# Moving the last slice of the up product ahead of the down product in a mixture-of-experts loop

### What is the reference?

```python
def expert_block(args):
    xblk, e = args
    h = xblk @ w1[e] + b1[e]            # 1024 -> 2048
    g, u = jnp.split(h, 2, axis=-1)
    g = jnp.minimum(g, SWIGLU_LIMIT)
    u = jnp.clip(u, -SWIGLU_LIMIT, SWIGLU_LIMIT)
    act = g * jax.nn.sigmoid(SWIGLU_ALPHA * g) * (u + 1.0)
    return act @ w2[e] + b2[e]          # 1024 -> 1024
...
y = jnp.zeros((N, D), yb.dtype).at[row_tok].add(yb * row_w[:, None].astype(yb.dtype))
```

### What does the change do?

Slice 7 of a block's up product is computed right behind slice 6, ahead of the down product of the block before; until now it came behind that down product.

```diff
@@ -1440,9 +1440,8 @@
                         up_bias(n, b)
                         up(n, b, now, range(4, 6))
                         before = weights_of(i * 2 + m)
-                        up(n, b, now, range(6, 7))
+                        up(n, b, now, range(6, 8))
                         down(i * 2 + m, m, before)
-                        up(n, b, now, range(7, 8))
             down(n_iters * 2, 0, weights_of(n_iters * 2))
```

### What did one profiled run look like?

One profiled execution on the slowest core, in us unless ns is written; L12 is line 12 of the kernel. 1 busy time (PEld: TensorE's weight loads), 2 busy tenths in 40 slices (PEclk: granted clock), 3 DMA queues, 4 the chain that ended last, 5 costly groups with the idle time before them and its releaser, 6 DMA issues.

```text
span 2912.8 us, 62643 instructions
## 1 busy us (share of the span) xinstructions
PE 2580.4 (89%) x22912; PEld 1102.3 (38%) x22913; DVE 1415.4 (49%) x2629; ACT 356.3 (12%) x910; POOL 646.9 (22%) x639
## 2 busy tenths in 40 slices
PE   8999999999989488799999989899899979997754
PEld 4644556544435223233333333233333323332212
DVE  4331456310143346466666656466556636664334
ACT  2000455300002100000000000000000000000002
POOL 0000000000001323234333323233333323332112
PEclk9999899999999699899999989999999989999877
DMA  4110000400054595911555465933885675569994
GB/s 137 58 43 0 8 8 1 152 22 29 0 183 123 154 352 201 353 24 24 196 195 195 147 242 193 364 100 120 315 300 199 249 262 180 195 240 387 388 376 137
DMA packets 166116, 499.13 MB, mean 171 GB/s; under 512 B 46273, under 2 KB 82497, under 8 KB 133057
## 3 DMA queue, kind: packets, MB, share of 16 engines
q1 hardware_dynamic: 108288, 459.90, 41.3%
q0 software_dynamic: 29168, 38.39, 7.2%
q10 hardware_dynamic: 28608, 0.19, 0.5%
HBM read 466.57 MB, written 32.15 MB: 171 GB/s over the span
## 4 chain that ended last, share of the span: by engine, by line
PE 45%; DMA 22%; issue 2%; DVE 1%; SPq 1%; DVEq 0%; ACT 0%; POOL 0%; ACTq 0%; POOLq 0%
PE xbank L1396 25%; PE xbank L1419 14%; DMA reg_r<-in_w 12%; DMA w_hi<-in_w 9%; PE xbank L1364 3%; PE xbank L1406 1%; PE xbank L1350 1%; PE xbank L1413 0%; SPq L991 0%; DVE reg_h L1326 0%; DMA stage<-xn_rows,idxg 0%; DMA w_hi<-in_b 0%; DVE reg_r L1296 0%; DMA reg_h<-acc_rows 0%; SPq L982 0%
## 5 line engine op out<-in xcount | busy, mean ns | idle before, releaser
L1296 DVE COPY reg_r<-reg_r 128x2048 f32 x580 | 680.3, 1228 | 395.4 <-issue 199.1
L1419 PE MATMUL xbank<-reg_r,stage 128*32 128x256 f32 x9280 | 561.5, 391 | 102.1 <-DMA reg_r<-in_w 102.1
L1396 PE MATMUL xbank<-reg_r,stage 128*32 128x512 f32 x4640 | 556.5, 617 | 104.3 <-DVE reg_r L1296 79.4
L1396 PE MATMUL xbank<-w_hi,stage 128*32 128x512 f32 x4640 | 584.8, 621 | 17.1 <-DMA w_hi<-in_w 17.0
L1419 PEld LDWEIGHTS xbank<-reg_r,stage 128*32 128x32 f32 x9280 | 287.3, 112 | 360.4 <-DMA reg_r<-in_w 130.7
L1396 PEld LDWEIGHTS xbank<-reg_r,stage 128*32 128x32 f32 x4640 | 146.7, 115 | 504.5 <-issue 396.4
L1044 POOL TENSOR_TENSOR idxs<-idxa,tok 128x1 int32<-128x1 int32 x145 | 44.0, 303 | 1039.0 <-ACT stage L1114 991.9
L1108 ACT ACTIVATE stage<-stage 128x256 f32<-128x256 f32 x145 | 60.5, 417 | 1746.2 <-DVE stage L1278 1746.2
L1047 POOL DMA_INDIRECT acc_rows<-stage,idxs x145 | 234.4, 1616 | 121.3 <-POOL idxs L1044 68.8
L1396 PEld LDWEIGHTS xbank<-w_hi,stage 128*32 128x32 f32 x4640 | 145.3, 113 | 290.4 <-issue 200.7
L1037 POOL DMA_INDIRECT stage<-xn_rows,idxg x147 | 226.7, 1542 | 120.9 <-POOL idxg L1034 112.4
(11 more groups left out here) (201 smaller groups left out, 2066.4 us busy)
## 6 DMA issues: line engine op xcount, KB each, us to landing
reg_r<-in_w SPq DMA_DIRECT2D x256, 1024.0 KB, 17.4
w_hi<-in_w SPq DMA_DIRECT2D x128, 1024.0 KB, 6.4
idxa<-slot_rows ACTq DMA_DIRECT2D x596, 0.2 KB
reg_r<-in_w_in SPq DMA_DIRECT2D x4, 2048.0 KB, 8.1
reg_g<-in_w_in SPq DMA_DIRECT2D x10, 512.0 KB, 3.8
reg_r<-in_x SPq DMA_DIRECT2D x8, 512.0 KB, 3.4
reg_r<-in_w_o SPq DMA_DIRECT2D x1, 4096.0 KB, 27.0
reg_h<-in_x SPq DMA_DIRECT2D x8, 512.0 KB, 7.7
```

What stands on the lines that cost most here:

```text
L1296: dve.tensor_copy(w1k[k], lo_from[:, bass.ds(slot, 1), k, :].rearrange("p o n -> p (o n)")).then_inc(w1_filled[k], 1)
L1396: ins = pe.matmul(up_bank[b][QB * c:QB * c + QB, :].rearrange("p (h k q) -> p h k q", h=2, q=QB), xT[b][:, QB * k:QB * k + QB], w1k[k].rea ...
L1419: ins = pe.matmul(y_bank[b][QB * j:QB * j + QB, 0:DG], actT[b][:, QB * k:QB * k + QB], w2r[:, k, j * DG:(j + 1) * DG], start=False, stop=( ...
```

### How fast was the old version?

| what | value |
|---|---|
| median of 3 executions | 2904.42 us (2898.68 to 2914.63) |
| the profiled execution's own time | 2914.63 us |
| its span in the trace | 2912.8 us |
| TensorE busy, whole span | 2580.4 us (89%) |
| VectorE busy, whole span | 1415.4 us (49%) |
| TensorE busy, 1000 to 2500 us of the span | 1352.0 us of 1500 |
| mean granted TensorE clock, 1500 to 2000 us | 0.95 of full |
| the 4 us from 1706 us (a change of expert): DMA engines, rate | share 1.04, 360 GB/s |

### What happened to the run time?

New time over old: 1.011, so slower.

| | before | after |
|---|---|---|
| median of 4 executions | 2903.29 us (2898.68 to 2914.63) | 2936.26 us (2929.81 to 2942.02) |
| ratio, 95% interval | 1 | 1.011 (1.0089 to 1.0132) |
| the profiled execution's own time | 2914.63 us | 2927.53 us |
| its span | 2912.8 us | 2925.7 us |
| TensorE busy | 2580.4 us | 2590.7 us |

The kernel became 33 us slower. The profiled executions lie only 13 us apart: that of before was the slowest of its four, and that of after, taken besides the four, was faster than any of them. A second pair of traces, further down, lies 25.6 us apart.

What follows compares the result with a forecast made beforehand. TensorE was taken as the limit, nearly gapless inside an expert. From 2904 us, 6 us kept at the expert changes and 2 us at the end gave 2904 - 8 = 2896 us, range 2872 to 2920 us.

Steps and rivals of the forecast that it cites:

- no change: Whole kernel: time within 0.5% of before, chance 0.45.
- the strongest way to the other side: At each expert change, slice 7's landing becomes a wait of about 1 us, delaying w2's release: 2928 us; slower chance 0.23.
- slice 7's landing would mostly be in time: At the change of expert, slice 7, needed 3.6 us sooner, was given no wait in the sum.
- work ahead of the w2 wait: At about 31 expert changes, slice 7's 0.86 us is done before the w2 wait: at most 27 us, 6 us expected.
- the quarter: At the expert changes, the share of the possible 27 us gain expected to stay: 6 us.
- the release of the old w2 is delayed: At each expert change, the down product ends and w2 is asked for 0.86 us later, with DMA queues only just busy.
- the end: At the kernel's last down product, a SwiGLU of about 3 us is no longer waited for: 2 us saved.
- the lower clock level behind each stall: Behind a stall at expert changes, 16 down-product matmuls took 1.94 us; its spread was part of the 2928 us case.

### Why was the prediction wrong?

The prediction was 2896 us (2872 to 2920) with "no change" as the likeliest case; measured were 2936 us, where the kernel before took 2903. What it named as the strongest way to the other side, a wait for slice 7 and 2928 us, is what happened; its sum left that out.

**The main cause.** With slice 7 ahead of the down product, TensorE meets it before its transfer has landed. Its waits for slices 4 to 7 rose from 17.0 to 54.7 us, and from 14.0 to 54.3 us in a second trace of each kernel. With the same order but slice 7's matmuls reading a tile that is always in SBUF, the kernel took 2901.7 us, 0.9967 of before, instead of 1.011; the same tile in the old order changed nothing (1.0004). So the wait, with what hangs on it, costs all of the loss and some 10 us more, which it ate of a real gain.

**The step that failed: that slice 7's landing would mostly be in time.** The forecast had a wait of about 1 us per change of expert only as a risk, and nothing in its sum. Measured: the kernel waited for slice 7 at each of the 31 changes, 47.8 us in all or 1.5 us each, where it had never waited for it before; the waits for slices 5 and 6 fell from 17.0 to 6.9 us. The profile before held a warning: slices 4 to 7 come through one queue one after the other, and TensorE already waited 19 times, 17.0 us in all, for the ones ahead of slice 7 (for slice 6 at 1795.87 us, for example). Where slice 6 has just landed, the next 1 MB, at some 420 GB/s (2 us stretches had 404 to 438), is 2.5 us behind it, while the new order wants it 0.86 us later: an estimate of 1.6 us of waiting. The size fits. The number of places would have come out too low: slice 7 was late at the other 13 changes as well, where nothing ahead of it had been waited for. The old order put a down product of 3.6 us into this gap.

**Right: work ahead of the w2 wait is worth something, and only part of 0.86 us per change.** The forecast kept 6 us of at most 27. The wait for w2 did fall from 102.1 to 72.2 us (93.6 to 77.2 in the second traces), but most of that is no gain: a TensorE that was held up by slice 7 comes to w2 later. With slice 7 read from the tile in SBUF, it was 92.9 us in the new order and 99.3 in the old, 6.4 us less, and the kernel took 0.9967 against 1.0004, some 10 us less. The rest lies in the waits for slices 4 to 6 (8.5 us against 16.7), of which the forecast had said nothing, and why they shrank isn't shown. That the gain was near the 6 us is partly luck, as the quarter was a guess.

**Right in kind: the release of the old w2 is delayed.** w2 was asked for 18.6 us on average after the first of the upper slices, and 21.1 us with the change: 2.5 us, of which the forecast had counted 0.86 in its sum and had the rest, slice 7's wait, in its other case. With slice 7 not waited for it was 19.3 us in the new order and 18.5 in the old, about the 0.86 us that the order alone was to cost. The forecast took the DMA queues to be only just still busy at that moment, five transfers of 1 MB at 360 GB/s being 14.6 us against 14.0. At the 404 to 438 GB/s of most 2 us stretches they take 12 to 13 us (an estimate), so the queues had less in hand than it assumed. Over the last six changes of expert, where the transfers set the pace, they run empty (a 2 us stretch at 104 GB/s) and an expert takes 34.9 us instead of 32.7. With the wait gone and the order kept it took 33.8: about half of the loss in this tail comes with the order, half with the wait.

The Trainium skill, page "DMA: Bandwidth & Descriptors", section "Rules for kernel authors", advises to issue a DMA early, compute, and wait on its semaphore late. The old order did the last of these, and the runs agree with the rule: with slice 7's transfer waited for ahead of a down product instead of behind it, the kernel took 33 us longer.

**Wrong: the end.** The last down product was to save about 2 us of waiting for its SwiGLU. From the wait for the last quarter of w2 to the end of the span it is 76.3 us before and 76.9 after, in the second traces. The reading was wrong: that down product wasn't waiting for its SwiGLU. In the first traces, before and then after, the SwiGLU's last instruction and the start of the down product were these:

```profile
2872.14 0.45 DVE L1286 STREAM_TRANSPOSE stage<-stage 128x256 f32<-128x256 f32 x1
...
2875.41 0.40 PE L1413 MATMUL xbank<-b2p,sel 96*32 96x256 bf16 x4 [5.18 <-issue]
```

```profile
2881.89 0.45 DVE L1286 STREAM_TRANSPOSE stage<-stage 128x256 f32<-128x256 f32 x1
...
2889.16 0.41 PE L1413 MATMUL xbank<-b2p,sel 96*32 96x256 bf16 x4 [5.63 <-issue]
```

The SwiGLU was done 2.8 us ahead of it before and 6.8 us after, and TensorE stood idle for over 5 us both times; "issue" means that the profile shows nothing that it waited for.

**Clock.** The forecast also spoke of the lower clock level behind each stall. In the second traces the granted clock over the last six experts is 0.82 instead of 0.85, and over the part of the expert loop ahead of them 0.96 against 0.95. It goes along with the stalls, but it isn't what made the kernel slower as a whole: with slice 7 not waited for it was 0.80 over the last six experts, and the kernel took 0.9967 of before. Within those six experts TensorE was busy for 136.9 us in that run, as in the kernel after (136.8), and for 129.5 us before, so the part of the tail that comes with the order may be in part the clock; no run tells the two apart.

**What was ruled out.** VectorE gets its input about 3.6 us sooner and then waits for gathered rows, 179.0 us in all instead of 27.0. With its SwiGLU held back until the down product was done, it waited 30.8 us, about as before, and the kernel took 2952.5 us, 1.0156 of before. And in the new order with slice 7 not waited for, VectorE waited 194.8 us for gathered rows, while the kernel took 0.9967 of before. So those waits cost nothing that shows. Why holding the SwiGLU back costs another 0.5% stays open.

**The other direction.** With slices 6 and 7 both behind the down product, the waits for the upper slices all but vanish (3.2 us) and those for w2 grow to 118.3 us; it took 1.0044 of before. One slice behind is the best of the three places: none is 1.011, two are 1.0044.

### What carries over to other kernels?

Before a product is moved ahead of another, look at when its operand lands, and not only at what the engine was waiting for: an operand that never shows in the list of waits may be just in time. If the transfer ahead of it in the same queue is already waited for, expect it to be late by one transfer less the work in between (here 1.6 us by estimate, 1.5 us measured on average). And work that releases a buffer should not stand behind a wait for a transfer, as the next request is then late too and the queues can run empty.

### What did the runs show of the hardware?

Where the transfers set the pace, 14 of 19 neighbouring 2 us stretches of the kernel before (2684 to 2722 us) show 404 to 438 GB/s moved for this one core, the two around the request for w2 about 362, and the mean over the 196 us of the last six experts was 398. The Trainium skill, page "DMA: Bandwidth & Descriptors", section "Specifications", states about 358 GB/s as the limit of HBM for one core; here, with a single core at work, the measured rate is higher, and it decides.

Two traces of one kernel, both of before, differed by 10.7 us in span (2912.8 and 2902.1), while the time of the last six experts agreed within 1 us (197.0 and 196.1). The rest, the stretch of 1594.5 or 1582.1 us ahead of them where TensorE sets the pace, differed by 12 us. The two traces of after were 0.6 us apart in the last six experts and 3.5 us ahead of them. So in both pairs the part paced by transfers repeated better.
